# Two heads of the third token tile are moved into the stage of the streamed table

### What does this kernel compute?

```
q = (h @ w_query).reshape(t, 8, 2, 128)
s = einsum('thpk,pek->thpe', q, sub_keys)          # 2 x 128 scores
s_a, i_a = top_k(s[:, :, 0], 16); s_b, i_b = top_k(s[:, :, 1], 16)
top_s, pos = top_k(s_a + s_b over 16 x 16 pairs, 16)
idx = the 16 expert numbers, i_a * 128 + i_b
g   = softmax(top_s)
act = gelu(einsum('thkd,td->thk', u_tab[idx], h))
y   = einsum('thk,thkd->td', g * act, v_tab[idx])  # x += g_f * y
```

### What does the change do?

Heads 6 and 7 of tile 2 leave the first part of `ORDER` and come right behind it, ahead of tile 3. So the first part has 22 items and 96 rows of v, and the second has 10 items and 160 rows of v, all of these added by VectorE; the accumulator of tile 2 goes on in PSUM from TensorE to VectorE and is finished before tile 3 starts. The matrix of tile 0 is made and spread earlier, that of tile 1 uses two one-hot buffers where it had three. The query chunks are packed closer. The one-hot products write PSUM with the four tokens of a group side by side, and ScalarE copies them out in that order (`keep_0`, `keep_1`). Once the first 16 blocks of the table are used, their matrix columns serve as row buffers: from item 27 on four take u rows and four v rows. The table starts with two buffers, goes on with three and has five from block 20. The input of tile 2's dots (`hx[2]`) is copied to and kept in a freed row buffer (`hx2_late`). Tiles 0 and 1 are finished ahead of the last v rows, and the load of `dft_pos` for the next layer moves behind the last of them.

```diff
-ORDER = [(0, 0), (2, 0), (0, 1), (0, 2), (2, 1), (0, 3), (0, 4), (2, 2), (0, 5), (0, 6), (2, 3), (0, 7),
-         (1, 0), (2, 4), (1, 1), (1, 2), (2, 5), (1, 3), (1, 4), (2, 6), (1, 5), (2, 7), (1, 6), (1, 7)]
+ORDER = [(0, 0), (2, 0), (0, 1), (0, 2), (0, 3), (2, 1), (0, 4), (0, 5), (2, 2), (0, 6), (0, 7),
+         (1, 0), (2, 3), (1, 1), (1, 2), (1, 3), (2, 4), (1, 4), (1, 5), (2, 5), (1, 6), (1, 7)]
 N1 = len(ORDER)
-ORDER = ORDER + [(3, h) for h in range(PH)]
+EARLY = N1 - 2 * PH
+ORDER = ORDER + [(2, h) for h in range(EARLY, PH)] + [(3, h) for h in range(PH)]
 ITEM = {th: n for n, th in enumerate(ORDER)}
 AHEAD = 2
+E0 = ITEM[0, PH - 1]
+N3 = ITEM[3, 0]
+NPE = EARLY * TOPK
+NDVE = (NITEM - N1) * TOPK
+N4 = 27
...
-CHUNK_AT = {0: (0, 2), 1: (2, 1), 2: (0, 3), 3: (1, 0), 4: (2, 2), 5: (1, 1), 6: (1, 2), 7: (2, 3), 8: (1, 3),
-            10: (3, 0), 11: (3, 1), 12: (3, 2), 13: (3, 3)}
-CHUNKS = [(0, 0), (2, 0), (0, 1)] + [CHUNK_AT[n] for n in sorted(CHUNK_AT)]
+CHUNK_AT = {0: [(0, 2), (0, 3)], 1: [(1, 0), (2, 1)], 2: [(1, 1)], 3: [(1, 2)], 4: [(1, 3)], 5: [(2, 2)], 6: [(2, 3)],
+            9: [(3, 0), (3, 1)], 10: [(3, 2), (3, 3)]}
+CHUNKS = [(0, 0), (2, 0), (0, 1)] + [tc for n in sorted(CHUNK_AT) for tc in CHUNK_AT[n]]
...
-for _i in range(PH):
+for _i in range(EARLY):
...
-    _at = 14 * TOPK + 1 + 5 * _g
+    _at = (E0 + 2) * TOPK + 1 + 4 * _g
...
-        c = s % 6 if s < N1 * TOPK else (s - N1 * TOPK) % 3
+        if s < N1 * TOPK:
+            c = s % 6
+        elif s < N4 * TOPK:
+            c = (s - N1 * TOPK) % 3
+        else:
+            c = (0, 1, 2, 6)[s % 4]
...
+def value_slots():
+
+    v_slot, v_nth, v_prev, used, last = [], [], [], [0] * 4, [None] * 4
+    for z in range(NPE + NDVE):
+        c = z % 3 if z < NPE + (N4 - 1 - N1) * TOPK else z % 4
+        v_slot.append(c)
+        v_nth.append(used[c])
+        v_prev.append(last[c])
+        used[c] += 1
+        last[c] = z
...
-        c = a % 3 if a < 18 else (0, 1, 2, 3, 4)[(a - 18) % 5]
+        c = a % 2 if a < 8 else (a - 8) % 3 if a < 20 else (a - 20) % 5
...
-        ab1 = [m.rearrange("p (s q n) -> p s q n", s=2, q=4) for m in row]
-        u_row = [r3[:, 1024 * i:1024 * (i + 1)] for i in range(4)] + row[0:2]
-        v_row = [modb[:, GM, :], r3[:, 4096:5120], r3[:, 5120:6144]]
-        d_row = row + [r1[:, 0:1024], r1[:, 1024:2048]]
+        ab1 = [m.rearrange("p (s q n) -> p s q n", s=2, q=4) for m in row[0:2]]
+        u_row = [r3[:, 1024 * i:1024 * (i + 1)] for i in range(4)] + row[0:2] + [r1[:, 1024:2048]]
+        v_row = [modb[:, GM, :], r3[:, 4096:5120], r3[:, 5120:6144], r2[:, 0:1024]]
+        d_row = row + [r1[:, 0:1024], r2[:, 1024:2048]]
+        hx2_late = row[2]
...
                         sp.wait_ge(w1_ps, NGRP * L + NGRP)
+                    if a == D_SLOT.index(2):
+                        sp.wait_ge(u_free, NROW * L + N3 * TOPK)
                     if D_PREV[a] is not None:
                         sp.wait_ge(d_free, NKEY * L + D_PREV[a] + 1)
                     sp.dma_start(d_row[D_SLOT[a]], peer_v[L][a * NKEY:(a + 1) * NKEY, :]).then_inc(d_in[D_SLOT[a]], 16)
                     if L == 0 and a == 100:
                         sp.dma_start(dft_ch_sb, dft_ch.rearrange("(k p) n -> p k n", p=P)).then_inc(wf_in[0], 16)
-                        sp.dma_start(dft_pos_sb, dft_pos.rearrange("(k p) n -> p k n", p=P)).then_inc(wf_in[1], 16)
                     if L == 0 and a == 110:
                         sp.dma_start(wf[:, 1], cols(w_fno, 1)).then_inc(wf_in[3], 16)
 
...
             sp.wait_ge(d_free, NKEY)
+            sp.wait_ge(v_dve, NDVE)
+            sp.dma_start(dft_pos_sb, dft_pos.rearrange("(k p) n -> p k n", p=P)).then_inc(wf_in[1], 16)
             sp.dma_start(wf[:, 0], cols(w_fno, 0)).then_inc(wf_in[2], 16)
...
+                    if s == N4 * TOPK:
+                        pool.wait_ge(d_free, NKEY * L + 16)
...
+                    elif prev is not None:
+                        pool.wait_ge(v_pe, NPE * L + prev + 1)
+                    gather(peer_v[L], v_row[V_SLOT[z]], t, h * TOPK + k, v_in[V_SLOT[z]])
...
-                        ins = pe.matmul(ps[:, 5 + g % 2, q * P:(q + 1) * P], ab0[g % 2][:, 1, q, :], ab0[g % 2][:, 0, q, :],
+                        ins = pe.matmul(ps[:, 5 + g % 2, :].rearrange("p (a q) -> p q a", q=4)[:, q, :], ab0[g % 2][:, 1, q, :], ab0[g % 2][:, 0, q, :],
                                         start=True, stop=True)
...
-                        ins = pe.matmul(ps[:, 2 + g % 2, q * P:(q + 1) * P], ab1[g % 3][:, 1, q, :], ab1[g % 3][:, 0, q, :],
+                        ins = pe.matmul(ps[:, 2 + g % 2, :].rearrange("p (a q) -> p q a", q=4)[:, q, :],
+                                        ab1[g % 2][:, 1, q, :], ab1[g % 2][:, 0, q, :],
                                         start=True, stop=True)
...
-                            key_scores(*CHUNK_AT[n])
+                        for i, tc in enumerate(CHUNK_AT.get(n, [])):
+                            if k == 1 + 8 * i:
+                                queries(*tc)
+                            if k == 4 + 8 * i:
+                                turn_queries(*tc)
+                            if k == 7 + 8 * i:
+                                key_scores(*tc)
...
-                    act.activation(w_sp[0][:, :, 4 * g:4 * g + 4].rearrange("p a q -> p q a"),
-                                   ps[:, 5 + g % 2, :].rearrange("p (q a) -> p q a", q=4), ACT.Copy).then_inc(w0_ok, 1)
+                    act.activation(w_sp[0][:, :, 4 * g:4 * g + 4],
+                                   ps[:, 5 + g % 2, :].rearrange("p (a q) -> p a q", q=4), ACT.Copy).then_inc(w0_ok, 1)
...
                         act.wait_ge(tr_ok, 3 * L + 2)
-                    if g >= 3:
-                        act.wait_ge(w1_ps, NGRP * L + g - 2)
+                    if g >= 2:
+                        act.wait_ge(w1_ps, NGRP * L + g - 1)
...
-                                   ps[:, 2 + g % 2, :].rearrange("p (q a) -> p q a", q=4), ACT.Copy).then_inc(w1_ok, 1)
+                    act.activation(w_sp[1][:, :, 4 * g:4 * g + 4],
+                                   ps[:, 2 + g % 2, :].rearrange("p (a q) -> p a q", q=4), ACT.Copy).then_inc(w1_ok, 1)
 
...
+                        if (n, k) == (N1 - 1, 15):
+                            act.wait_ge(u_free, NROW * L + max(s for s in range(N1 * TOPK) if U_SLOT[s] == 3) + 1)
+                            act.activation(hx2_late, hx[2], ACT.Copy).then_inc(hx2_ok, 1)
...
+                for i, t in ((1, 0), (2, 1), (3, 3)):
                     done_square(i, t)
                 act.wait_ge(var_ok[L + 1], 1)
...
                         dve.wait_ge(hn_ok, NT * L + NT)
                     if s == N1 * TOPK:
-                        dve.wait_ge(hx3_ok[L], 1)
+                        dve.wait_ge(hx2_ok, L + 1)
+                    if s == N3 * TOPK:
+                        dve.wait_ge(hx3_ok, L + 1)
+                    against = hx2_late if t == 2 and n >= N1 else hx[t]
                     c = U_SLOT[s]
...
                     gate = gg_pre(N1 + z // TOPK)[:, z % TOPK:z % TOPK + 1]
                     if z % TOPK == 0:
-                        dve.wait_ge(w_ok, 2 * PH * L + PH + z // TOPK + 1)
-                    dve.wait_ge(v_in[c], 16 * (V_USES[c] * L + zz // VS + 1))
+                        dve.wait_ge(w_ok, 2 * PH * L + EARLY + 1 + z // TOPK)
                     if z == 0:
+                        dve.wait_ge(v_pe, NPE * (L + 1))
+                    if z == (N3 - N1) * TOPK:
+                        dve.wait_ge(v_dve, NDVE * L + z)
+                        finish(0, 2, acc)
+                        dve.wait_ge(y_ok, NT * L + 1)
+                    dve.wait_ge(v_in[c], 16 * (V_USES[c] * L + V_NTH[NPE + z] + 1))
+                    if z == (N3 - N1) * TOPK:
                         dve.tensor_scalar(acc, v_row[c], gate, None, ALU.mult).then_inc(v_dve, 1)
                     else:
-                        dve.wait_ge(v_dve, HK * L + z)
+                        if z:
+                            dve.wait_ge(v_dve, NDVE * L + z)
                         dve.scalar_tensor_tensor(acc, v_row[c], gate, acc, ALU.mult, ALU.add).then_inc(v_dve, 1)
 
...
+                        if n == NITEM and k == 3:
+                            dve.wait_ge(d_free, NKEY * (L + 1))
+                            for i in range(2):
+                                finish(1 + i, i, ps[:, 4 + 2 * i:6 + 2 * i, :].rearrange("p a n -> p (a n)"))
...
-                finish(1, 3, acc)
-                dve.wait_ge(d_free, NKEY * L + NKEY)
-                for i in range(2):
-                    finish(2 + i, i, ps[:, 4 + 2 * i:6 + 2 * i, :].rearrange("p a n -> p (a n)"))
+                dve.wait_ge(v_dve, NDVE * (L + 1))
+                finish(3, 3, acc)
             dve.wait_ge(wfin_in, 16)
             mean(0, NT, DEPTH, NT)
             inverse(0, NT, DEPTH, 1)

```

(85 more changed lines are left out.)

39 lines of the change are left out of this document (15 added, 24 removed).

### What does the profiler show before the change?

How to read it: one execution, slowest core, us unless ns; L and a number is a source line. 1 busy time by engine, 2 the same in 40 slices (tenths; PEclk the granted TensorE clock), 3 DMA queues, 4 the chain that set the end, 5 groups by cost and what they waited for, 6 DMA issues and landing times.

```text
span 3583.1 us, 27058 instructions
## 1 busy us (share of the span) xinstructions
PE 2630.2 (73%) x7540; PEld 1332.6 (37%) x7540; DVE 2464.1 (69%) x5309; ACT 957.2 (27%) x2169; POOL 1867.2 (52%) x1659
## 2 busy tenths in 40 slices
PE   8999997565565465499999885666554465599996
PEld 3546773222222223444443432222222224344442
DVE  3563437787888878966655438788778878866655
ACT  2003331011136575700000211111156657400000
POOL 0001214777777775544443016777777784544442
PEclk9999999788777787599999998898877786699998
DMA  8671025999999997799999147999999997899997
GB/s 298 235 257 71 1 75 177 330 324 324 339 334 340 337 351 271 236 378 386 380 389 382 67 139 250 325 337 343 328 320 335 335 336 241 287 378 373 376 393 279
DMA packets 295942, 1044.13 MB, mean 291 GB/s; under 512 B 30336, under 2 KB 30720, under 8 KB 295424
## 3 DMA queue, kind: packets, MB, share of 16 engines
q0 software_dynamic: 231744, 847.35, 65.6%
q1 hardware_dynamic: 64064, 195.21, 14.4%
HBM read 1040.34 MB, written 2.10 MB: 291 GB/s over the span
## 4 chain that ended last, share of the span: by engine, by line
DMA 29%; PE 22%; POOL 21%; DVE 17%; issue 9%; ACT 1%; SPq 0%; DVEq 0%; ACTq 0%; POOLq 0%
POOL r L581 15%; DMA r<-peer_v,idx 11%; DMA modb<-peer_v,idx 11%; POOL modb L581 6%; DMA r<-peer_u,idx 5%; PE ps L937 3%; DVE r L1434 3%; DVE ps L1551 3%; PE ps L789 3%; DMA modb<-peer_u,idx 2%; PE ps L721 2%; PE ps L731 2%; PE ps L811 2%; PE ps L872 2%; PE ps L739 2%
## 5 line engine op out<-in xcount | busy, mean ns | idle before, releaser
L581 POOL DMA_INDIRECT r<-peer_u,idx x768 | 883.4, 1150 | 689.2 <-DVE r L1434 316.0
L1434 DVE CUSTOM_DVE_ANT_0 r<-r 128x1024 f32<-128x1024 f32 x768 | 925.6, 1223 | 356.7 <-DMA r<-peer_u,idx 351.9
L937 PE MATMUL ps<-r 128*128 128x512 f32 x680 | 421.1, 753 | 366.7 <-DMA r<-peer_v,idx 316.2
L581 POOL DMA_INDIRECT r<-peer_v,idx x340 | 395.8, 1164 | 285.5 <-DVE ps L1551 213.8
L1008 PE MATMUL ps<-r 128*128 128x512 f32 x1152 | 507.8, 596 | 13.0 <-DMA r<-peer_v 13.0
L1008 PE MATMUL ps<-modb,r 128*128 128x512 f32 x896 | 398.6, 597 | 17.4 <-DMA modb<-peer_v 17.3
L581 POOL DMA_INDIRECT modb<-peer_u,idx x256 | 315.7, 1233 | 128.4 <-issue 76.2
L1434 DVE CUSTOM_DVE_ANT_0 modb<-modb,r 128x1024 f32<-128x1024 f32 x256 | 308.2, 1223 | 85.1 <-DMA modb<-peer_u,idx 82.5
L937 PEld LDWEIGHTS ps<-r 128*128 128x128 f32 x680 | 138.4, 225 | 589.0 <-issue 465.3
L937 PE MATMUL ps<-modb,r 128*128 128x512 f32 x344 | 200.3, 712 | 210.5 <-ACT r L1157 112.9
L1008 PEld LDWEIGHTS ps<-r 128*128 128x128 f32 x1152 | 219.5, 191 | 292.8 <-issue 274.1
(11 more groups left out here) (194 smaller groups left out, 3456.6 us busy)
## 6 DMA issues: line engine op xcount, KB each, us to landing
r<-peer_v SPq DMA_DIRECT2D x144, 512.0 KB, 6.8
modb<-peer_v SPq DMA_DIRECT2D x112, 512.0 KB, 6.8
r<-w_mod POOLq DMA_DIRECT2D x20, 2048.0 KB, 8.5
r<-w_query SPq DMA_DIRECT2D x8, 2048.0 KB, 12.4
r<-w_qkv SPq DMA_DIRECT2D x6, 2048.0 KB, 11.4
r<-peer_u,idx POOLq DMA_INDIRECT x768, 6.1
r<-w_mod SPq DMA_DIRECT2D x4, 2048.0 KB, 16.0
r<-bias_in SPq DMA_DIRECT2D x3, 2048.0 KB, 11.1
```

The source lines that it names most:

```text
L581: pool.indirect_dma_start(out=dst, out_offset=None, in_=table, in_offset=bass.IndirectOffsetOnAxis(ap=idx[:, t, col:col + 1], axis=0)).the ...
L937: ins = pe.matmul(ps[:, half, :], diag[:, z % 4, :], v_row[z % VS][:, half * BIG:(half + 1) * BIG], start=(z == 0), stop=(z == HK - 1), sk ...
L1434: dve.tensor_tensor_reduce(u_row[c], u_row[c], hx[t], 1.0, 0.0, ALU.mult, ALU.add, out).then_inc(u_free, 1)
```

### What were the times without the change?

| | before |
|---|---|
| median of 3 runs | 3580.8 us |
| profiled execution | 3584.9 us |
| its span | 3583.1 us |
| TensorE busy | 2630.2 us (73%) |
| VectorE busy | 2464.1 us (69%) |
| ScalarE busy | 957.2 us (27%) |
| GpSimd busy | 1867.2 us (52%) |
| moved by DMA | 1044.13 MB, mean 291 GB/s |
| granted TensorE clock, mean | 0.867 |
| chain that ended last | DMA 29%, TensorE 22%, GpSimd 21%, VectorE 17%, issue 9% |

### What happened to the run time?

Run time stayed within half a per cent, up by 0.37%.

| | before | changed |
|---|---|---|
| median | 3581.7 us (20 runs) | 3595.65 us (20 runs, 3580.71 to 3611.96) |
| ratio to before | | 1.0037, 95% interval 1.0022 to 1.0053 |
| span of the profiled execution | 3583.1 us | 3609.0 us |

The kernel became slower by 0.37%, about 14 us. The profiled execution of the changed kernel is one of its longer ones (3610.8 us), so the two traces differ by 25.9 us, more than the medians.

What follows compares the result with a forecast made beforehand. DMA and GpSimd were taken to bound gathering ahead of the table, TensorE and DMA the stage beside it. The move near nothing, side effects 16 to 18 us per layer, about 33 in all: 3548 us, range 3505 to 3595.

Steps and rivals of the forecast that it cites:

- the move: Heads 6 and 7 of tile 2 going from first to second part: near nothing by itself, since the bytes are the same.
- the earlier finish: Layer end: tiles 0 and 1 finished ahead take 4 to 5 us off the 9.8 from last add to square root.
- the slower start of the table: Second part: with fewer blocks in flight at first, the table takes 450 us, and some 200 rows pass beside it.
- What bounds each part: Ahead of the table DMA and GpSimd hold gathering, while VectorE has gaps; beside the table TensorE and DMA are full.
- 84 us less per layer in the first part: First part: 64 fewer gathers from about 800 us for 512; 84 us off rather than 64 x 1.56 = 100.
- The second part: 85 us more: Second part, per layer: from 600 to 685 us, with spreading, table and left-over rows counted.
- the added copy and finish: In VectorE's path: a copy and a finish cost 4 us, set against the gains.
- The stretch behind the table: After the table's end: about 60 of 320 rows remain, at 1.6 us each 95 us.
- The feared way: Behind the table VectorE's dots and adds make rows take 2.2 us: 3615 us; slower by over 0.3% had chance 0.16.
- 16 to 18 us of side effects per layer: Gains from plain copies, earlier finish, four v buffers and moved load, less a copy and finish; about 33 us in all.
- The copies of the one-hot products: Spreading ahead of the table: each copy falls from 1041 to 597 ns, saving 8 to 10 us.
- the later load: Between the layers: moving the 2 MB load saves about 5 us in one layer.

### Why was the prediction wrong?

The main cause of the outcome is the move itself: what two heads cost behind the end of the streamed table is more than what they save ahead of it. One kernel had the order of the kernel before put back, the finish of tiles 0 and 1 back behind the last v rows, and the fourth buffers two items later, as its first part is two items longer; all other side changes were kept. It took 3586.49 us, 0.9995 of the kernel before. With the table also started by three buffers again, it took 3556.14 us, 0.9925. The changed kernel stands at 1.0037. Against the first the move costs 15 us (0.42%, uncertain by 0.23), and that already includes what the earlier finish gives. Against the second it costs 40 us (1.12%); there it is also charged with the slower start of the table that it brings. The traces of the changed kernel and the first of these show the exchange: the two first parts are 149 us shorter together, and what follows them in each layer is 165 us longer.

The prediction forecast 3548 us, faster, in a range from 3505 to 3595. The median came out at 3595.65 and on the other side. Two steps failed. The move was put at near nothing, 84 us off and 85 us on in each layer, and cost 15 us. The side effects were to give 33 us, some 9 of them by the earlier finish; in the old order, without that finish and with the slower start of the table, they gave nothing (0.9995). The term that was missed by most is that start. The forecast put the whole table at 450 us, 16 us above the 434 us of matmuls alone; but the kernel before, with its quick start, had already taken 459.2 and 444.6 us, so against it the slower start was in effect put at nothing. The changed kernel's table took 472.3 and 464.6 us.

Of the 59 us between the forecast gain (33 us) and the difference of the two traces (25.9 us longer), 20 lie in the first parts and 37 in the table. The other terms miss by less than 10 us each, up and down, and nearly cancel.

**What bounds each part: half right.** TensorE and DMA are both full beside the table, as forecast (50.00 of 50 us busy, DMA share 0.94 to 1.03). But the first part was read as held by DMA and GpSimd because the DMA share was 0.92 to 0.96 in two windows. It has two kinds of items. Those with v rows take mostly 34 to 37 us, those without about 30 us, and in the latter VectorE is busy 45 to 46 of 50 us while the DMA share is 0.83 to 0.84. There a v row is added by TensorE, which has time, beside dots that VectorE must do anyhow. Leaving 64 v rows out of the kernel before saved 51.7 us, 0.81 us a row; leaving the same 64 out of the changed kernel saved some 76 us, 1.2 us a row. For these rows alone the move thus costs about 25 us, uncertain by some 15.

**84 us less per layer in the first part: mis-sized.** It was 69.6 and 78.8 us. The forecast started from 800 us where the parts had taken 819.7 and 830.8, and let the mean per item fall from 33.3 us (800 / 24) to 32.5 (716 / 22), since a smaller share of the items carries v rows. The mean stayed at 34.1 and 34.2 us in the changed kernel, where it had been 34.2 and 34.6. An estimate by the two kinds of items, 4 fewer of 35.0 and 35.9 us and 2 more of 30.8 and 30.4, gives 78 and 83 us less, so the 84 was near by luck. The rest was lost in the items with v rows that remained: they took 36.0 and 36.2 us on average. What made them longer was not separated.

**The second part: 85 us more, mostly right in kind.** With the spreading, the buffers and the added copy and finish, all reckoned among the side effects, the forecast for it comes to some 74 us more. It was 94.2 and 95.3. The stretch behind the table was forecast at 95 us for about 60 gathers and measured 86.3 and 91.2. The table took 22 and 15 us more than its 450, which more than ate what the stretch behind it saved. The feared way, in which VectorE's dots and adds pace the end, is not what happens: with the last 32 adds per layer cut to 16 of 1024 columns that stretch still took 73.2 and 85.0 us. (Its price was also added up wrongly: 36 us more in each layer lead from 3548 us to 3620, not 3615.) The gathers pace the end. In the 50 us from the table's end in the second layer, GpSimd spends 36.17 us issuing 33 of them, at 0.97 of the DMA engines' time. The Trainium skill, page "Perfetto Trace Analysis", section "DMA Instruction — SWDGE (GPSIMD)", says that the end which the profiler gives to such an instruction is the end of descriptor generation and not of the transfer. The trace agrees: a gather's instruction takes about 1.15 us and its rows land a median of 6.2 us after issue.

**16 to 18 us of side effects per layer: this is the step that turned the sign.** The move was called near nothing and the whole gain was laid on these. The copies of the one-hot products fell as forecast, from 1041 to 586 ns, but the time up to the table's first matmul fell by only 2.4 and 2.7 us, not 8 to 10: ScalarE did not set that pace, it only waited longer (30.1 us instead of 21.6). Even in the kernel before its wait there was for TensorE, and TensorE's for the one-hot rows that VectorE writes. The earlier finish gave 4.8 us at the end of the kernel, as forecast. Between the layers it gave 6.0 with the later load in it, where the two were to give 9 to 10; what the load's move alone is worth was not separated. Against them stands the slower start of the table, 13 and 20 us more for the table as a whole. Its size as a cost in the old order is known: put back to three buffers it gave 28.5 us in one pair of runs and 30.4 in another. In the changed kernel, whose table no longer ends the stage, its cost is not known; the move brings it, as the third buffer holds the input of tile 2's dots.

**Order and side changes need each other.** The early finish costs much in the old order: VectorE stood 39.88 us in it at the end of the first layer, and with the quick start the kernel took 1.0068 of the kernel before with the early finish (3605.86 us) and 0.9925 with the late one. In the changed order it waits for nothing, as the table is through. The range missed by under 1 us, but it was centred on a gain that the measured exchange does not have.

### What carries over to other kernels?

Price a piece of work at both places it can stand, by what its neighbours leave idle there: the average cost of a gather (1.6 us) was twice the cost of a v row that rides beside another engine's work (0.81 us). When two streams end together and both fill the DMA engines, more work in their shared stage is not hidden by either: the second parts grew by 189.5 us for 128 gathers, 1.5 us each, while the first parts gave back 148.4 us, 1.2 us each. Price a side change against what the kernel measured and not against the ideal: the table's 450 us looked like a cost over 434 and were none over the 459.2 and 444.6 that it had taken. And when a change is taken apart by undoing one piece, look in the trace for waits that only the mixture has, before its time is believed.

### What did the runs show of the hardware?

What one more v row costs, gather and add together, depends on what it stands beside: 0.81 us in the first part, 1.2 in the second. The stream of whole blocks together with gathers moved 377 and 397 GB/s in the two windows of the changed kernel shown above, gathers alone behind it at most 352 at nearly the same DMA share (0.97 against 0.99 to 1.02). Writing the one-hot products so that ScalarE reads and writes PSUM and SBUF in the same order cut a copy of 128x512 numbers from 1041 to 586 ns, while TensorE's 128x128 products into every fourth PSUM column took 416 ns, as long as those into adjacent ones (426). Where TensorE stood and gathers went on alone, its granted clock was 0.50.
